# Weight loads in step with TensorE, x on GpSimd's queue, and squares on VectorE in a decoder block

### Which function is being tuned?

```python
h = rms_norm(x, ln_pre_mix)                     # x: (2, 8192, 1024) f32
z = h @ w_in + b_in                             # 4008 columns
c_q, c_kv, k_r, fq, fk, fv, f_logit, ga, gb = split(z)
q = rms_norm(c_q, q_a_norm) @ w_uq;  q_rot = rope(q_rot)       # 8 heads, 64 + 32
c_kv = rms_norm(c_kv, kv_a_norm); k_nope, v = c_kv @ w_uk, c_kv @ w_uv; k_rot = rope(k_r)
y_mla = causal_attention(q, [k_nope, k_rot], v) @ w_o_mla
y_fox = causal_attention(fq, fk, fv, cumsum(log_sigmoid(f_logit))) @ w_o_fox
merged = sigmoid(ga) * y_mla + sigmoid(gb) * y_fox
x = x + rms_norm(merged @ w_out, ln_post_mix)
h2 = rms_norm(x, ln_pre_mlp)
x = x + rms_norm(square(relu(h2 @ w_ff1)) @ w_ff2, ln_post_mlp)
```

### Which lines change?

- In the planner, each transfer that GpSimd issues now also waits for the TensorE task emitted just before it (`pace`); this shapes the order of the list, and adds no wait to the program. The planner's DMA is now one wire that serves three queues in turn.
- x tiles from the fifth on are issued by GpSimd, not SyncE. Weight loads are emitted in chunks 2 to 7 (before: 0, 1 and 4 to 7); the rope tables move from chunk 0 to chunk 1.
- Once attention runs, sums of squares of the norms go from ScalarE to VectorE, and the reciprocal root is taken once for four tiles. In the output stage (W, h2) the squares are on VectorE too.
- All gates are tanh with an affine step on VectorE; before, blocks 1 and 2 took Exp, Ln, Exp on ScalarE.
- PSUM evacuations may go to either engine throughout (before: VectorE alone once attention runs), as the planner finds it.
- The first gain vector is spread over partitions by TensorE, and the attention outputs are stored in halves.

```diff
     def pe(self, cost, *task, stream="y"):
...
+        self.last = task
     def on(self, eng, lag, *task):
...
+        if eng == "pool" and is_dma(name) and self.last:
+            self.pace[task] = self.last
...
-            for n in set(ns):
+            for n in set(ns + [self.pace.get(task, task)]):
...
     def ev(*task):
-        P.on("any" if early[0] else "dve", 250, *task)
+        P.on("any", 250, *task)
...
-    def norm(n):
-        P.on("act", 0, "norm_st", n)
-        P.on("dve", 2200, "norm_mul", n)
+    def eng_sq():
+        return "act" if early[0] else "dve"
+    def norm_sq(n):
+        P.on(eng_sq(), 0, "norm_sq", n)
+        if n < 4 or n % 4 == 3:
+            P.on("act", 1500, "norm_rs", rs_of(n))
+    def norm_mul(n):
+        P.on("dve", 0, "norm_mul", n)
...
     def x_load(n):
-        P.on("sp", 0, "x_ld", n)
+        P.on("pool", 0, "x_ld", n)
...
-            if p + 1 < 16:
-                out.append((0.0, lambda t=t: norm(4 * (p + 1) + t)))
+            n2 = [4 * (p + 1) + 2 * (t % 2) + i for i in range(2)] if p + 1 < 16 else []
+            for n in n2:
+                out.append((0.0, lambda n=n, f=norm_sq if t < 2 else norm_mul: f(n)))
             out += slots[t]
...
+            if t >= 2:
+                for n in n2:
+                    out.append((0.5, lambda n=n: transposes(n)))
+                    if p + 2 < 16:
+                        out.append((0.0, lambda n=n: x_load(n + 4)))
-            if p < 2 or 4 <= p < 8:
+            if 2 <= p < 8:
                 out.append((0.0, lambda: emit_pref(pref, 1)))
             elif p >= 8:
                 out.append((0.0, lambda: emit_pref(pref2, 1)))
...
-        P.on("act", 1000, "W_st", j, t)
+        P.on("dve", 900, "W_sq", j, t)
+        P.on("act", 2400, "W_rs", j, t)
...
-                    if k in (0, 3):
-                        e.activation(out=eg[:], in_=eg[:], func=AF.Tanh, scale=0.5).then_inc(*signal(*task))
-                    else:
-                        e.activation(out=eg[:], in_=eg[:], func=AF.Exp, scale=-1.0).then_inc(*signal(*task))
...
-                        e.activation(out=eg[:], in_=eg[:], func=AF.Ln, bias=cst[:, 1:2]).then_inc(*signal(*task))
...
-                        e.activation(out=sgst[:], in_=eg[:], func=AF.Exp, scale=-1.0).then_inc(*signal(*task))
+                    e.activation(out=eg[:], in_=eg[:], func=AF.Tanh, scale=0.5).then_inc(*signal(*task))
...
         def vector(e, dve):
+            def square_sum(out, src, accum, task):
+                e.scalar_tensor_tensor(out=out, in0=src, scalar=1.0, in1=src, op0=ALU.mult, op1=ALU.mult, accum_out=accum).then_inc(*signal(*task))
```

More of the change, by code:

```diff
@@ L63 @@
       "FF2_ev": 746, "tr_ev": 690, "kproj_ev": 750, "krotT_ev": 412, "ukproj_ev": 686, "uvproj_ev": 687, "qfox_ev": 750, "qfull_ev": 552, "qT_ev": 690,
-      "h2T_ev": 690, "gate_act": lambda k, h: 1050 if k in (0, 3) else 3500, "exp": lambda g: sum(150 + 0.87 * n for _, n, _ in exps(GROUPS[g][4])), "oT_ev": 690}
+      "h2T_ev": 690, "gate_act": 1050, "exp": lambda g: sum(150 + 0.87 * n for _, n, _ in exps(GROUPS[g][4])), "oT_ev": 690}
 NS_ACT = {"tr_ev": 1020, "kproj_ev": 690, "krotT_ev": 590, "ukproj_ev": 600, "uvproj_ev": 600, "qfox_ev": 680, "qfull_ev": 492, "qT_ev": 1020, "h2T_ev": 1020}
-KB = {"x_ld": 512, "gbcA_ld": 512, "mask_ld": 16, "pos_ld": 80, "rowt_ld": 16, "bckr_ld": 80, "tri_ld": 64, "wC_ld": 672, "wfk_ld": 512, "wfv_ld": 2048, "wukv_ld": 512,
+KB = {"x_ld": 512, "gbcA_ld": 4, "mask_ld": 16, "pos_ld": 80, "rowt_ld": 16, "bckr_ld": 80, "tri_ld": 64, "wC_ld": 672, "wfk_ld": 512, "wfv_ld": 2048, "wukv_ld": 512,
@@ L79, in __init__ @@
         self.tasks = []
+        self.last, self.pace = None, {}
     def pe(self, cost, *task, stream="y"):
@@ L123, in orders @@
         kind = {id(line[x]): x[0] for x in line}
-        order, free, wire = {e: [] for e in ENGINES}, {e: 0.0 for e in ENGINES}, {e: 0.0 for e in ENGINES}
+        order, free, wire = {e: [] for e in ENGINES}, {e: 0.0 for e in ENGINES}, 0.0
+        queue = {e: collections.deque() for e in ("sp", "act", "pool")}
+        served = {id(q): 0 for q in queue.values()}
         now, events, count, seq = 0.0, [], 0, 0
@@ L144, in orders @@
                     free[e] = now + (550 if e == "pool" else 60)
-                    wire[e] = max(wire[e], now) + KB[task[0]] * (8.0 if e == "pool" else 4.0)
-                    end = wire[e] + 1800
+                    events.append((free[e], seq, None))
+                    parts = -(-KB[task[0]] // 64)
+                    queue[e] += [(KB[task[0]] / parts * 4.4, None)] * (parts - 1) + [(KB[task[0]] / parts * 4.4, task)]
                 else:
                     free[e] = now + cost
-                    end = free[e] + 80
-                events += [(free[e], seq, None), (end, seq, task)]
+                    events += [(free[e], seq, None), (free[e] + 80, seq, task)]
+            if wire <= now:
+                turn = [q for q in queue.values() if q]
+                if turn:
+                    cost, task = min(turn, key=lambda q: served[id(q)])[0]
+                    q = min(turn, key=lambda q: served[id(q)])
+                    q.popleft()
+                    seq += 1
+                    served[id(q)] = seq
+                    wire = now + cost
+                    events.append((wire, seq, None))
+                    if task is not None:
+                        events.append((wire + 1600, seq, task))
             assert events, [q[0][2] for e in lines for q in lines[e] if q]
@@ L167, in orders, with rs_of @@
         return order
+def rs_of(n):
+    return n if n < 4 else n // 4 * 4
 def is_dma(name):
-    return name.endswith(("_ld", "_st", "_cast")) and name not in ("norm_st", "cq_st", "W_st", "h2_st", "y_st")
+    return name.endswith(("_ld", "_st", "_cast"))
 def piece_groups(j, q):
@@ L258, in make_plan @@
     P.on("act", 1, "sin0")
+    for hf in range(2):
+        y(900, "gbcA", hf)
+        P.on("dve", 0, "gbcA_ev", hf)
     y(100, "colb")
     P.on("dve", 3, "colb_ev")
-    def norm(n):
-        P.on("act", 0, "norm_st", n)
-        P.on("dve", 2200, "norm_mul", n)
+    def eng_sq():
[6 more added lines that the diff above has]
+        P.on("dve", 0, "norm_mul", n)
     def transposes(n):
@@ L276, in ckr @@
         P.on("dve", 250, "ckr_ev", p, t)
-        P.on("act", 800, "ck_sq", p, t)
+        P.on(eng_sq(), 800, "ck_sq", p, t)
     def ckr_tail(p):
@@ L356, in cq @@
         P.on("dve", 250, "cq_ev", k, t)
-        P.on("act", 800, "cq_st", k, t)
-        P.on("dve", 2400, "cqn", k, t)
+        P.on(eng_sq(), 800, "cq_sq", k, t)
+        if t == 3:
+            P.on("act", 1500, "cq_rs", k)
+            for tt in range(4):
+                P.on("dve", 2200, "cqn", k, tt)
     def qfox(k, m):
@@ L385, in gate @@
             P.on("act", 1000, "gate_act", k, gi // 2)
-            if k in (0, 3):
-                P.on("dve", 1900, "gate_fin", k, gi // 2)
+            P.on("dve", 1900, "gate_fin", k, gi // 2)
             P.on("sp", 4500, "sg_st", k, gi // 2)
@@ L437, in y_steps @@
                 out.append((0.0, lambda: emit_pref(pref2, 1)))
-        if p == 0:
-            out.insert(len(slots[0]) + 3, (0.0, rope_tables))
         if p == 1:
+            out.insert(0, (0.0, rope_tables))
+        if p == 2:
             out.append((0.0, lambda: P.on("sp", 0, "ropeo_ld")))
@@ L446, in make_plan @@
     for n in range(4):
-        norm(n)
+        norm_sq(n)
         P.now += 2500
+        norm_mul(n)
         transposes(n)
@@ L503, in pv @@
             P.on("dve", 250, "o_ev", u)
-            if u % 8 == 7 and j < 3:
-                P.on("sp", 1200, "o_st", j, u // 8 % 2)
+            if u % 4 == 3 and j < 3:
+                P.on("sp", 1200, "o_st", u // 4)
     def x_step(g):
@@ L583, in W @@
         P.on("sp", 6900, "x1_st", j, t)
-        P.on("act", 6900, "h2_st", j, t)
-        P.on("dve", 8800, "h2_mul", j, t)
+        P.on("dve", 6900, "h2_sq", j, t)
+        P.on("act", 8400, "h2_rs", j, t)
+        P.on("dve", 9000, "h2_mul", j, t)
     def WB(j, t):
@@ L667, in make_plan @@
             P.on("dve", 1100, "y_sum", j, t)
-            P.on("act", 1200, "y_st", j, t)
+            P.on("act", 1200, "y_rs", j, t)
             for hf in range(2):
@@ L858, in build_program @@
         wof = wfv[:].rearrange("p a b -> p (a b)").rearrange("p (k d) -> p k d", d=D)
-        osb = sb(es0, "osb", [128, 4, 512], BF16)
+        osb = sb(es0, "osb", [128, 2, 4, 256], BF16)
         KT = sb(esX, "KT", [96, NKV, 2048], BF16, "right")
@@ L922, in build_program @@
         qmst = sgst[0:96, :].rearrange("p (h t) -> p h t", h=8)
+        grow = eg[0:1, :]
         qf = eg[:, 0:768]
@@ L949, in build_program @@
         esP.close()
-        P_TASKS = ("gbcB_ld", "ot_ld", "oT", "oT_ev", "sg_ld", "Y", "Y_ev", "mg", "xo_ld", "W", "W_ev", "W_st", "W_mul", "W_add",
-                   "x1_st", "h2_st", "h2_mul", "h2T", "h2T_ev", "H2_st")
```

(115 more changed lines are left out.)

84 lines of the change are left out of this document (29 added, 55 removed).

### What does the profiler show before the change?

One profiled execution on the slowest core, in us unless ns is written; L12 is line 12 of the kernel. 1 busy time (PEld: TensorE's weight loads), 2 busy tenths in 40 slices (PEclk: granted clock), 3 DMA queues, 4 the chain that ended last, 5 costly groups with the idle time before them and its releaser, 6 DMA issues.

```text
span 2327.0 us, 51218 instructions; the slowest of 8 cores (2305.9 to 2327.0 us)
## 1 busy us (share of the span) xinstructions
PE 1988.4 (85%) x18530; PEld 1156.1 (50%) x18530; DVE 722.9 (31%) x1450; ACT 1444.8 (62%) x2215; POOL 318.8 (14%) x416
## 2 busy tenths in 40 slices
PE   3426799889999899999559888988988999999998
PEld 2213466545665466555335555555555544444443
DVE  4204566735555354433012001301211151101011
ACT  3314576478888787777548999898898741313131
POOL 6401100000000010000111000100200131313131
PEclk9657899999999999999679999997998999999999
DMA  7998666435554354543884445433433154120201
GB/s 173 186 135 178 183 178 188 142 106 151 167 160 119 96 151 116 142 130 106 172 180 125 121 114 142 127 107 113 127 105 100 52 164 154 37 69 22 73 19 55
DMA packets 143483, 290.07 MB, mean 125 GB/s; under 512 B 29099, under 2 KB 87366, under 8 KB 140294
## 3 DMA queue, kind: packets, MB, share of 16 engines
q1 hardware_dynamic: 133232, 256.32, 38.3%
q0 software_dynamic: 8800, 29.84, 8.9%
q10 hardware_dynamic: 1206, 0.63, 0.2%
HBM read 241.40 MB, written 83.56 MB: 140 GB/s over the span
## 4 chain that ended last, share of the span: by engine, by line
PE 57%; ACT 20%; DMA 11%; issue 6%; DVE 4%; SPq 1%; POOL 1%; ACTq 1%; DVEq 0%; POOLq 0%
PE yb L1009 16%; ACT PT L1397 15%; PE sp L1139 11%; PE sp L1009 5%; PE oa L1162 5%; PE sp L1208 5%; DMA KTm<-kust 3%; DMA otu<-OD 3%; DMA KTf<-kfst_k 3%; PE oa L1009 3%; PE oa L1208 2%; PE yb L1208 2%; PE yb L1185 2%; DMA sgt<-SG 1%; ACT xn L1331 1%
## 5 line engine op out<-in xcount | busy, mean ns | idle before, releaser
L1397 ACT ACTIVATE PT<-sp 128x1024 bf16<-128x1024 f32 x960 | 935.2, 1022 | 249.0 <-PE sp L1139 230.9
L1139 PE MATMUL sp<-QQ,KT 96*128 96x512 bf16 (+12 forms) x3328 | 659.6, 309 | 87.4 <-ACT PT L1397 61.2
L1162 PEld LDWEIGHTS oa<-VV,PT 128*128 128x128 bf16 x7680 | 370.2, 100 | 195.2 <-issue 27.2
L1162 PE MATMUL oa<-VV,PT 128*128 128x65 bf16 x7680 | 405.0, 197 | 0.0
L1139 PEld LDWEIGHTS sp<-QQ,KT 96*128 96x128 bf16 (+1 forms) x3328 | 230.0, 100 | 201.7 <-issue 141.1
L1009 PE MATMUL sp<-h2T,wff 128*128 128x512 bf16 x640 | 142.4, 379 | 0.0
L1009 PE MATMUL yb<-hTo,wG 128*128 128x512 bf16 x512 | 123.1, 384 | 14.9 <-DVE eg L1597 12.3
L1009 PE MATMUL yb<-wfv,hT 128*128 128x512 bf16 x432 | 110.4, 402 | 29.6 <-ACT kfst_k L1279 18.8
L1397 ACT ACTIVATE PD<-sp 128x512 bf16<-128x512 f32 (+3 forms) x256 | 94.1, 442 | 27.4 <-PE sp L1144 24.0
L1420 ACT ACTIVATE rl<-sp 128x512 bf16<-128x512 f32 x80 | 47.2, 597 | 99.3 <-PE sp L1009 89.3
L1617 DVE RECIPROCAL rd<-oa 128x4 f32<-128x4 f32 x64 | 11.3, 177 | 302.7 <-PE oa L1162 302.7
(11 more groups left out here) (330 smaller groups left out, 2489.4 us busy)
## 6 DMA issues: line engine op xcount, KB each, us to landing
xt<-xb SPq DMA_DIRECT2D x64, 512.0 KB, 4.7
VV<-Vm SPq DMA_DIRECT2D x40, 520.0 KB, 4.4
VV<-Vf SPq DMA_DIRECT2D x40, 520.0 KB, 4.1
KT<-KTm SPq DMA_DIRECT2D x80, 256.0 KB
KT<-KTf SPq DMA_DIRECT2D x80, 256.0 KB
KT<-KR SPq DMA_DIRECT2D x80, 128.0 KB
Vf<-vst SPq DMA_DIRECT2D x16, 520.0 KB, 5.3
Vm<-vmst SPq DMA_DIRECT2D x16, 520.0 KB, 5.4
```

The costliest lines, as they stand in the source:

```text
L1139: i = e.matmul(SP[sp][:, off:off + N], lhsT=KT[0:dk, n % NKV, (kb % 16) * 128:(kb % 16 + 1) * 128], rhs=QQ[0:dk, u % NQ, c0:c0 + N], start ...
L1162: i = e.matmul(OA[a][:, s * 65:(s + 1) * 65], lhsT=p128, rhs=VV[:, n // 2 % NVV, vo:vo + 65], start=new, stop=(last and blocks == 1))
L1397: i = e.activation(out=dst, in_=src, func=AF.Exp, scale=float(96 ** -0.5) if pr < 4 else 0.125)
```

### What were the times without the change?

| what | value |
|---|---|
| median of 3 runs | 2330.12 us (2321.32 to 2536.4) |
| profiled execution | 2328.55 us, span of its slowest core 2327.0 us |
| TensorE busy | 1988.4 us (85%) |
| ScalarE busy | 1444.8 us (62%) |
| VectorE busy | 722.9 us (31%) |
| GpSimd busy | 318.8 us (14%) |
| chain that ended last | TensorE 57%, ScalarE 20%, DMA 11%, issue 6%, VectorE 4% |
| HBM | read 241.40 MB, written 83.56 MB |

### Faster or slower?

New time over old: 0.9367, so faster.

| | before | after |
|---|---|---|
| median | 2329.48 us | 2182.38 us (2173.72 to 2380.47, 4 runs) |
| ratio to before, 95% interval | | 0.9367 [0.9309, 0.9425] |
| span of the profiled execution | 2327.0 us | 2175.8 us |
| TensorE busy, mean clock of the slowest core | 1988.4 us, 0.936 | 1949.1 us, 0.975 |
| ScalarE busy | 1444.8 us | 1330.9 us |

What follows compares the result with a forecast made beforehand. The prediction took DMA, not TensorE, to bound the kernel in two stretches where the change acts. Sum: 2330 - 90 - 40 - 15 + 5 = 2190 us, range 2125 to 2260.

Steps and rivals of the forecast that it cites:

- The start: 90 us: 60 to 300 us: casts and gate weights fill the DMA early; moving them under attention gives 90 us back.
- The first-MLP weights: 40 us: 1100 to 1300 us: TensorE waits 40.5 us for attention outputs behind 8 MB of weights; spreading those gives about 40 us.
- ScalarE: 15 us less 5 us for the middle: Last attention part: squares leaving ScalarE give 15 us; middle, 300 to 1100 us: VectorE pays what ScalarE saves, plus 5 us.
- The other side: x tiles queue behind casts, VectorE empties PSUM late, middle loses the start's gain: about 2320 us; within 2% 0.09.

### Why the prediction came out right, though two of its terms were wrong

The forecast was 2190 us and the kernel took 2182.38 us. The start was forecast rightly. That the total was so near is luck beyond that: one term that was too large and one that was too small cancelled.

**The main cause.** Two things made the change faster. One is the pacing: the planner places each transfer of GpSimd behind the TensorE task emitted before it, and this order of GpSimd's list keeps 32 casts (8.4 MB) and 12 of the 16 gate-weight loads out of the first 200 us: the first exponential of attention starts at 204.9 us instead of 295.8 us. The other is that ScalarE has less to do while attention runs, 1129 instead of 1218 us: the attention part, from the first to the last exponential, takes 1476 instead of 1545 us. The runs separate the two:

| kernel | first exponential, us | attention part, us | the same, median of 8 cores | ScalarE busy in it, us | ratio to before |
|---|---|---|---|---|---|
| before | 296 | 1545 | 1536 | 1218 | 1 |
| before, pacing added | 206 | 1565 | 1555 | 1219 | 0.9726 |
| after, pacing taken out | 296 | 1491 | 1473 | 1132 | 0.9778 |
| after, all squares on ScalarE | 205 | 1516 | 1511 | 1192 | 0.953 |
| after, three-pass gates | 213 | 1504 | 1497 | 1158 | 0.9501 |
| after, output squares on ScalarE | 204 | 1512 | 1504 | 1154 | 0.9489 |
| after | 205 | 1476 | 1471 | 1129 | 0.9367 |

The first exponential follows the pacing alone (the 213 us are one core's; the median there is 204). The attention part follows ScalarE's work: by the medians 1471 and 1473 us with 1129 and 1132 us of it, 1497 to 1511 with 1154 to 1192, 1536 and 1555 with 1218 and 1219. Without the pacing the rest of the change made 62 of the 65 us.

**The start: 90 us, right.** The step was: TensorE is busy half of the time and at clocks of 0.65 to 0.86 up to 300 us, because casts that nobody needs fill the DMA; moving them gives 90 us. It gave 91 us, and 90 us with the pacing as the only change. No wait was added to the program; the neighbours in GpSimd's list hold the casts back, as the step said. In the kernel after, for example, a copy of `hTo` kept GpSimd idle for 59.90 us until TensorE was done, and the next cast started behind it (start, us, in brackets the idle time):

```profile
396.41 0.50 POOL L1836 DMA_DIRECT2D FF2b<-w_ff  x1
456.81 1.42 POOL L1854 COPY hTo<-hT 128x256 bf16<-128x256 bf16 x4 [59.90 <-PE yb L1051]
...
459.92 0.51 POOL L1836 DMA_DIRECT2D FF2b<-w_ff  x1
```

With pacing alone no x load stood there, and the start was as short: GpSimd's other work is enough. The Trainium skill, in "DMA: Bandwidth & Descriptors", section "Queues, rings and completion order", says that each DMA engine takes turns between the queues it has work for. No run here shows the turns themselves. What the trace before shows is that the longest store of SyncE in the chain took 47.06 us while GpSimd's queue took 79.3% of the engines' time; and bringing the x tiles on either queue gave the same time within the intervals (0.9339 and 0.9367 of before).

**The first-MLP weights: 40 us, not shown.** The step was: TensorE waits 40.5 us for one read of attention outputs behind these weights, so spreading the weights gives 40 us. (The row counts three waits, the longest of 32.0 us.) The wait did go, from 40.5 to 1.9 us in the same stretch. But the attention part did not become that much shorter by the pacing: it grew by 19 us where the pacing was the only change, and in the kernel after it is 3 us shorter with pacing than without (medians of the eight cores). With pacing alone one new jam is plain: from 920 to 960 us the DMA share is 0.95 to 1.00, a store takes 27.74 us, and TensorE is busy 12.65 of 40 us. This failed as a step: a wait that was taken out of one place was priced at its full length without asking what else limits that part. What replaced it in the full change was not isolated; each edit of the planner also reorders all engines, so the 3 and the 19 us are not pure prices of the wait.

**ScalarE: 15 us less 5 us for the middle, mis-sized.** The step looked for ScalarE's price only in the 45.7 us that TensorE waited for exponentials late in the kernel, and took the middle as full on TensorE, so that what ScalarE saves there VectorE pays. Undone one at a time, the squares cost 38 us (those of the output stage alone 28) and the one-pass gates 31 us: 69 us against the 10 that were counted, and each of these ratios lies with its whole interval above that of the kernel after. The attention part grew by 40 us for 62 us of ScalarE's work put back (all squares), by 28 for 28 (the gates, where a part can be the buffer that three passes hold longer) and by 36 for 25 (output squares). The gates' loss stands before their last matmul, in the middle that the step took as full on TensorE, where ScalarE is busy 135 to 153 of 200 us. VectorE took on 70 us in the attention part (516 to 586) and the part still became shorter.

With pacing alone at 64 us the measured terms sum to 133 of 147 us, with pacing as the last thing added, 96 us, to 165: the parts do not add strictly. Evacuations by either engine, one root for four tiles and stores in halves were not tried one by one. The start is the same in both measures of pacing; the difference is the attention part, which pacing alone lengthens; why it does so only there was not isolated. The forecast had 130 us for pacing and 10 for the rest.

**The other side** that was named, x tiles queueing behind casts and a middle that loses what the start gains, did not come: the x queue changed nothing, and with all squares back on ScalarE the kernel was 38 us slower, not faster. A small loss shows elsewhere, at the end, which took 495 us instead of 486. TensorE waited 7.3 us there for reading back the second MLP weight (1.8 before); the rest was not followed up.

### To carry to other kernels

Cut two traces at the same events (first and last instruction of a kind), not at the same times, and compare the work of each engine in each part: that showed here which part of the change made which part shorter. A transfer that nobody needs for a long time belongs behind the work that needs the DMA now, and an issuing engine's list can hold it back without a wait; look then for where the held-back transfers come together again. Where two engines feed each other all the time, the one with the lower busy share can still set the pace (here 0.65 to 1.4 us of time for each microsecond put back on it); ask what its work costs by moving some, not by the waits that are put down to it.

### What did the runs show of the hardware?

The granted clock rose in the attention part too. There the same matmuls (15365 and 15388 recorded) kept TensorE busy 1364 us at a mean clock of 0.95 before and 1331 us at 0.98 after, 33 us less; how much of the 69 us gained there comes from this was not separated. With only the output squares on ScalarE, the clock from 1240 to 1680 us was 0.93 instead of 1.00, although TensorE's waits for exponentials behind 1105 us were at most 1.5 us long. That fits with 25 us on ScalarE costing 36 us, but no run holds the clock fixed, so it is not shown as the cause. In the jam with pacing alone TensorE was busy 8.28 and then 4.37 of 20 us, and the granted clock was 0.79 and 0.53, near the lower of its two levels (1.2 of 2.4 GHz). Eight matmuls of one form took 3.45 us right behind the wait of 23.70 us, and eight of the same form 1.89 us from 960.51 us on:

```profile
955.63 3.45 PE L1013 MATMUL yb<-hTo,wG 128*128 128x512 bf16 x8 [23.70 <-DVE sgst L1289]
...
960.51 1.89 PE L1013 MATMUL yb<-hTo,wG 128*128 128x512 bf16 x8
```

The Trainium skill, in "TensorE: Matmul & The Clock Gate", section "HAM oscillation — how this bites in real kernels", says that a wait for data can throttle TensorE again, so that the next piece of work starts slow; the trace agrees: the first matmuls behind this wait took 3.45 us for 1.89, in a window at 0.53, and the next window (960 to 980 us) has 1.00.
